# The bias of the adaptive modulation: by a matmul from twelve rows, or by an add from one padded row

## The edit

The bias becomes a single row on partition 9 of a zeroed tile `bada` of 128 partitions, and is added while the product is copied out of PSUM; the selecting matrix gets ones in row 9, so that the second matmul brings it to each output row. The matmuls from `b12` go. The bias of each unit has a transfer of its own on the sync queue, and the product of a unit waits for it. The first two weight halves are issued after the first six ring tiles instead of before them. `relin` and `relrow` shrink from 128 partitions (16 copies of each head) to 8, and `relrow_d` is written from those 8.

```diff
-        b12 = at("b12", [NADA, 512], A(132.5))
+        bada = at("bada", [P, 4, 512], A(132.5))
-        relin = at("relin", [P, NREL], A(135))
-        relrow = at("relrow", [P, P - 1 + BAND], A(124))
+        relin = at("relin", [H, NREL], A(127))
+        relrow = at("relrow", [H, P - 1 + BAND], A(124))
...
-            return s[f"ada_in{h % 2}"], 32 + 16 * (h // 2 + 1)
+            return s[f"ada_in{h % 2}"], 48 + (32 if h % 2 == 0 else 16) * (h // 2 + 1)
...
+            def ada_bias(u, signal):
+                sp.dma_start(bada[BIASROW:BIASROW + 1, u % 4, :],
+                             bass.AP(b_ada.tensor, b_ada.offset + u * 512, [[512, 1], [1, 512]])).then_inc(signal, 16)
...
             for u in range(NFIRST):
                 for i in range(2):
                     sp.dma_start(afirst[u][:, 4 * i:4 * i + 4, :], ada_cols(4 * i, u)).then_inc(s[f"ada_in{u}"], 16)
+            sp.wait_ge(s["consts"], 2)
+            for u in range(NFIRST):
+                ada_bias(u, s[f"ada_in{u}"])
...
                     sp.dma_start(ahalf[h % 2][:], ada_cols(4 * (h % 2), u)).then_inc(s[f"ada_in{h % 2}"], 16)
-
-            ada_halves(0, 2)
+                    if h % 2 == 0:
+                        sp.wait_ge(s["mod_sb"], u - 3)
+                        ada_bias(u, s["ada_in0"])
...
                 if u == NSLOT:
-                    ada_halves(2, 11)
+                    ada_halves(0, 11)
...
+            nc.gpsimd.memset(bada[:], 0.0).then_inc(s["consts"], 1)
...
-            pool.dma_start(relin[:], bass.AP(rel_bias.tensor, rel_bias.offset, [[NREL, H], [0, RREP], [1, NREL]])
-                           ).then_inc(s["rel_in"], 16)
+            pool.dma_start(relin[:], rel_bias[0]).then_inc(s["rel_in"], 16)
...
-            pool.dma_start(relrow_d.rearrange("h (r c) n -> (h r) c n", r=RREP),
-                           relrow[:].unsqueeze(1).to_broadcast([P, P // RREP, P - 1 + BAND])
+            pool.dma_start(relrow_d, relrow[:].unsqueeze(1).to_broadcast([H, P, P - 1 + BAND])
                            ).then_inc(s["rel_out"], 16)
...
-            act.dma_start(b12[:], b_ada[0].rearrange("(u n) -> u n", n=512)).then_inc(s["c_in"], 16)
...
+            link(V.tensor_tensor(sumsel[:], sumsel[:], ident[:, BIASROW:BIASROW + 1].to_broadcast([P, 32]), ALU.max))
...
-                V.tensor_copy(modc[:, u % 2, :], ps[:, (4 if u < 7 else 0) + u % 2, :]).then_inc(s["mod_sb"], 1)
+                V.tensor_tensor(modc[:, u % 2, :], ps[:, (4 if u < 7 else 0) + u % 2, :], bada[:, u % 4, :],
+                                ALU.add).then_inc(s["mod_sb"], 1)
...
             def modulation(u):
-                pe.wait_ge(s[f"ada_in{u}"], 32)
+                pe.wait_ge(s[f"ada_in{u}"], 48)
...
-                mm(out, ident[0:NADA, u:u + 1].to_broadcast([NADA, n]), b12[:], start=True, stop=False)
-                mm(out, sumsel[:, 0:n], modc[:, u % 2, :], start=False, stop=True).then_inc(s["bc_ps"], 1)
+                mm(ps[0:n, (6 if u < 7 else 2) + u % 2, :], sumsel[:, 0:n], modc[:, u % 2, :], start=True, stop=True
+                   ).then_inc(s["bc_ps"], 1)
...
-                    mm(ps[:, 6 + side, :], ident[0:NADA, u:u + 1].to_broadcast([NADA, P]), b12[:], start=True, stop=False)
-                    last = mm(ps[:, 6 + side, :], spread[:, side, :], modc[:, u % 2, :], start=False, stop=True)
+                    last = mm(ps[:, 6 + side, :], spread[:, side, :], modc[:, u % 2, :], start=True, stop=True)
```

More of the change, by code:

```diff
@@ L177, in build @@
         kk = at("kk", [P, 2, DA], A(144))
-        NADA = 6 * D // 512
-        RREP = P // H
-        relin = at("relin", [P, NREL], A(135))
-        relrow = at("relrow", [P, P - 1 + BAND], A(124))
+        relin = at("relin", [H, NREL], A(127))
+        relrow = at("relrow", [H, P - 1 + BAND], A(124))
         c_sb = at("c_sb", [SEQS + 1, D], A(124))
         modc = at("modc", [P, 2, 512], A(128.5))
-        b12 = at("b12", [NADA, 512], A(132.5))
+        bada = at("bada", [P, 4, 512], A(132.5))
         mod9 = at("mod9", [SEQS + 1, 512], A(106))
@@ L333, in cols @@
             return [w[:, 0:4, c * n:(c + 1) * n], w[:, 4:8, c * n:(c + 1) * n]]
+        NADA = 6 * D // 512
         NFIRST = 4
         NHALF = 2 * (NADA - NFIRST)
+        BIASROW = SEQS + 1
         IN_NORM = 6
@@ L719, in _ @@
             act.dma_start(c_sb[0:SEQS, :], c_sample).then_inc(s["c_in"], 16)
-            act.dma_start(b12[:], b_ada[0].rearrange("(u n) -> u n", n=512)).then_inc(s["c_in"], 16)
             act.dma_start(c_sb[SEQS:SEQS + 1, :], c_prompt).then_inc(s["c_in"], 16)
             vec_all(act, g1[:], norm1_g, D, s["mods1"])
-            act.wait_ge(s["c_in"], 48)
+            act.wait_ge(s["c_in"], 32)
             nc.scalar.activation(c_sb[:], c_sb[:], ACT.Silu).then_inc(s["c_in"], 1)
@@ L736, in _ @@
                     nc.scalar.copy(shift1[:, side, u * 512:(u + 1) * 512], bank(6 + side)).then_inc(s["bc_sb"], 1)
-            act.wait_ge(s["consts"], 2)
+            act.wait_ge(s["consts"], 3)
             highs = [0]
@@ L1057, in _ @@
             n = P - 1 + BAND - 4 * P
-            V.tensor_copy(relrow[:, 4 * P:], bass.AP(relin, n, [[NREL, P], [-1, n]])).then_inc(s["rel_sb"], 1)
+            V.tensor_copy(relrow[:, 4 * P:], bass.AP(relin, n, [[NREL, H], [-1, n]])).then_inc(s["rel_sb"], 1)
             for u in range(2, 4):
@@ L1339, in _ @@
             dve.wait_ge(s["rconst"], 1)
-            dve.wait_ge(s["consts"], 2)
+            dve.wait_ge(s["consts"], 3)
             def b3(x2, n):
@@ L1537, in _ @@
             pe.wait_ge(s["consts"], 1)
-            pe.wait_ge(s["c_in"], 49)
+            pe.wait_ge(s["c_in"], 33)
             n = SEQS + 1
@@ L1567, in modulation_rows @@
                 pe.wait_ge(s["bc_sb"], max(8, u + 3))
-                out = ps[0:n, (6 if u < 7 else 2) + u % 2, :]
-                mm(out, ident[0:NADA, u:u + 1].to_broadcast([NADA, n]), b12[:], start=True, stop=False)
-                mm(out, sumsel[:, 0:n], modc[:, u % 2, :], start=False, stop=True).then_inc(s["bc_ps"], 1)
+                mm(ps[0:n, (6 if u < 7 else 2) + u % 2, :], sumsel[:, 0:n], modc[:, u % 2, :], start=True, stop=True
+                   ).then_inc(s["bc_ps"], 1)
             rows_at = {4: 7, 6: 8, 8: 9, 10: 10, 12: 11}
@@ L1885, in _ @@
             router_t(NT - 1)
-            pe.wait_ge(s["consts"], 2)
+            pe.wait_ge(s["consts"], 3)
             pe.wait_ge(s["ranks"], 1)
```

## The program it belongs to

```python
mod = silu(c) @ w_ada + b_ada          # 9 rows x 6144, in 12 units of 512 columns
shift1, scale1, gate1, shift2, scale2, gate2 = split(mod, 6)
h = rmsnorm(x) * (1 + scale1) + shift1
...
s = s + rel_bias[:, clip(q_pos - k_pos, -128, 128) + 128]
```

## Baseline

| | before |
|---|---|
| median time | 1764.16 us |
| the profiled execution: time, span | 1777.24 us, 1775.6 us |
| TensorE busy | 1606.4 us (90%) |
| VectorE busy | 946.7 us (53%) |
| ScalarE busy | 751.2 us (42%) |
| mean granted TensorE clock | 0.945 |
| DMA moved | 363.95 MB |

### Its profile

One profiled execution on the slowest core, in us unless ns is written; L12 is line 12 of the kernel. 1 busy time (PEld: TensorE's weight loads), 2 busy tenths in 40 slices (PEclk: granted clock), 3 DMA queues, 4 the chain that ended last, 5 costly groups with the idle time before them and its releaser, 6 DMA issues.

```text
span 1775.6 us, 22810 instructions
## 1 busy us (share of the span) xinstructions
PE 1606.4 (90%) x8777; PEld 1334.4 (75%) x8777; DVE 946.7 (53%) x1105; ACT 751.2 (42%) x877; POOL 229.4 (13%) x258
## 2 busy tenths in 40 slices
PE   5779999888899999999998992599999999999977
PEld 1257886656799899999997871488888888888853
DVE  1541013774212632222225547488888888988857
ACT  0331123764210221211122222177787777878753
POOL 2000103500000000000000004112121211111013
PEclk7679999999899999999998995699999999999988
DMA  9646423306511102211136321399999999999957
GB/s 332 194 140 202 141 69 127 129 1 236 187 36 45 39 22 71 68 54 50 54 93 211 128 105 74 135 414 398 393 395 388 404 390 400 389 400 395 404 198 286
DMA packets 144939, 363.95 MB, mean 205 GB/s; under 512 B 11907, under 2 KB 70307, under 8 KB 128354
## 3 DMA queue, kind: packets, MB, share of 16 engines
q1 hardware_dynamic: 121416, 289.69, 44.3%
q0 software_dynamic: 18512, 55.71, 9.1%
q10 hardware_dynamic: 4938, 17.51, 2.4%
HBM read 324.42 MB, written 47.89 MB: 210 GB/s over the span
## 4 chain that ended last, share of the span: by engine, by line
PE 77%; DMA 9%; DVE 9%; issue 3%; ACT 2%; SPq 0%; DVEq 0%; ACTq 0%; POOL 0%; PEldq 0%; POOLq 0%
PE ps L1586 13%; PE ps L1588 12%; PE ps L1587 12%; PE ps L1914 5%; PE ps L1915 5%; PE ps L1921 5%; DMA mraw<-in_w_e_down_dram 5%; PE ps L1941 3%; PE ps L1942 3%; PE ps L1949 3%; PE ps L1719 2%; PE ps L1548 1%; PE ps L1697 1%; PE ps L1709 1%; DMA afirst<-in_w_ada_dram 1%
## 5 line engine op out<-in xcount | busy, mean ns | idle before, releaser
L1074 DVE TENSOR_TENSOR mlo<-mraw,mhi 128x2048 fp32r<-128x2048 f32 x188 | 425.1, 2289 | 69.3 <-ACT mhi L940 69.1
L940 ACT CAST mhi<-mraw 128x2048 fp32r<-128x2048 f32 x192 | 360.8, 1915 | 102.2 <-DMA mraw<-in_w_e_down_dram 99.7
L1586 PE MATMUL ps<-hTh,ring_r 128*128 128x384 f32 x864 | 294.3, 341 | 8.2 <-DVE Y L1252 4.0
L1588 PE MATMUL ps<-hTh,ring_r 128*128 128x384 f32 x864 | 292.4, 338 | 0.0
L1587 PE MATMUL ps<-hTl,ring_r 128*128 128x384 f32 x864 | 292.3, 338 | 0.0
L1914 PE MATMUL ps<-mhi,xTh 128*128 128x512 f32 x512 | 204.1, 399 | 2.6 <-DVE xTl L1074 2.4
L1915 PE MATMUL ps<-mhi,xTl 128*128 128x512 f32 x512 | 201.1, 393 | 0.0
L1586 PEld LDWEIGHTS ps<-hTh,ring_r 128*128 128x128 f32 x864 | 164.8, 191 | 19.8 <-issue 9.2
L1587 PEld LDWEIGHTS ps<-hTl,ring_r 128*128 128x128 f32 x864 | 164.8, 191 | 0.0
L1588 PEld LDWEIGHTS ps<-hTh,ring_r 128*128 128x128 f32 x864 | 164.6, 191 | 0.0
L1074 DVE TENSOR_TENSOR ring_r<-ring_f,ring_r 128x1024 fp32r<-128x1024 f32 x56 | 68.2, 1224 | 141.8 <-ACT ring_r L745 141.5
(11 more groups left out here) (310 smaller groups left out, 2435.7 us busy)
## 6 DMA issues: line engine op xcount, KB each, us to landing
mraw<-in_w_e_gate_dram SPq DMA_DIRECT2D x64, 1024.0 KB, 10.4
mraw<-in_w_e_up_dram SPq DMA_DIRECT2D x64, 1024.0 KB, 10.4
mraw<-in_w_e_down_dram SPq DMA_DIRECT2D x64, 1024.0 KB, 11.6
ring_f<-in_w_in_dram SPq DMA_DIRECT2D x80, 256.0 KB, 4.5
ahalf<-in_w_ada_dram SPq DMA_DIRECT2D x16, 1024.0 KB, 5.4
y_d<-yy ACTq DMA_DIRECT2D x32, 512.0 KB, 7.4
y_d<-zrow POOLq DMA_DIRECT2D x68, 128.0 KB, 2.1
afirst<-in_w_ada_dram SPq DMA_DIRECT2D x8, 1024.0 KB, 18.2
```

The lines of the kernel that those rows point to most:

```text
L940: nc.scalar.copy(mhi[j][:], mraw[j][:]).then_inc(s["gu_hi" if j < 4 else "d_hi"], 1)
L1074: V.tensor_tensor(out, value, high.bitcast(F32), ALU.subtract).then_inc(sig, 1)
L1586: mm(out, xh, wh, start=start, stop=False)
L1588: return mm(out, xl, wh, start=False, stop=stop)
```

## Forecast, written ahead of the run

It placed the effect in the first 200 of 1764 us, on a chain through the first modulation weights, TensorE and later weight halves, with TensorE full from 115 us. -19 + 12 + 4 = -3 us gave 1761 us, range 1750 to 1771.

## Timing with the edit

Change in run time: +0.96%.

| | before | after |
|---|---|---|
| median of five runs | 1764.16 us | 1783.77 us |
| range of the five | 1760.19 to 1777.24 | 1778.84 to 1786.24 |
| ratio to before, 95% interval | | 1.0096 (1.0069 to 1.0124) |
| the profiled execution: time, span | 1777.24, 1775.6 | 1777.34, 1775.7 |
| TensorE busy | 1606.4 us | 1572.1 us |

The kernel became slower, by about 1%. The ratio is not the quotient of the two medians (1.0111), since more executions than these five are on record, 21 of after from 1777.34 to 1793.16 us. What they show is where the work moved.

What follows compares the result with a forecast made beforehand.

Steps and rivals of the forecast that it cites:

- -19 for the bias matmuls that go: Adaptive modulation: removing the twelve-row bias matmuls saves 12.6 us in the spread form and about 7 in the row form.
- +12 for a first product that waits for its bias row: Start of modulation: TensorE's unbroken stretch starts 8.7 us later, and the first unit's product adds 3.6 us.
- +4 for writing the relative-bias rows from 8 partitions: Relative-bias write beside weight-half loads: fewer DMA engines may carry it, so a load waits longer, +4 us (0 to 10).
- The slow case, "half the engines, twice the time": Relative-bias write: half the engines, twice the time, two halves held; +15 us in place of +4, giving 1772 us.
- 34.5 was expected: Sync queue: the bias row, issued behind eight weight transfers (8.4 MB), lands near 34.5 us and TensorE starts there.
- The head: Stretch up to the normalisation's first tile: called even, the bias matmuls' saving and the late start taken together.
- The first halves behind the ring tiles: Weight loads: issuing the first halves behind the ring tiles costs nothing, as they are used only at 68 us.
- VectorE's add in place of a copy: Copying the product out: the add is a copy with one more operand, taken as free.

Runs made afterwards that it cites:

- the kernel with 16 rows: The kernel after, with the relative-bias rows on 16 partitions (two copies of each head) instead of 8: 1765.06 us, ratio to before 0.9977 (0.9939 to 1.0015).

## Looking back

### Why the prediction was wrong

It said 1761 us (1750 to 1771) from -19 for the bias matmuls that go, +12 for a first product that waits for its bias row, and +4 for writing the relative-bias rows from 8 partitions. Measured: 1783.77 us, a ratio of 1.0096 (1.0069 to 1.0124).

- **The main cause, and the step that failed: the relative-bias rows written from 8 partitions, taken at +4 us (0 to 10).** It costs about 26 us. With those rows alone put back on 128 partitions the kernel took 1757.91 us, 25.9 us less than after, and ran at 0.9945 of before (0.9921 to 0.9969). With those rows alone narrowed in the kernel before, it took 1802.66 us against 1768.72 (1.0219, interval 1.0175 to 1.0264). The wait was named rightly: the write holds up the loads of the halves of the modulation weights (1024 KB each), on which TensorE waits. The size was not. The 3068 KB landed after 67.4 us instead of 17.3, and TensorE stood idle for the halves and the bias rows queued behind them for 33.3 us instead of 9.3; with the rows back on 128 partitions it was 15.0.
- **The slow case, "half the engines, twice the time", 1772 us, was too mild for the same reason.** The engines were busy to about a half indeed, but the write took four times as long. Engines are not its limit: from the same 8 neighbouring partitions, two transfers that kept nearly all engines busy moved 52 GB/s against 49; from 8 partitions sixteen apart, half of the engines moved 97 GB/s, as 16 neighbours did with all of them (99). So the limit lies in what neighbouring source partitions share on the way out. The Trainium skill, SBUF — State Buffer, section on the DMA port swizzle, says that DMA bandwidth depends on how many of 16 ports the partitions reach, at 27.2 GB/s a port; by its formula partitions 0 to 7 reach 2 ports (an estimate of 54 GB/s), 0 to 15 reach 4 (109), and those eight sixteen apart also 4. The measured 49, 99 and 97 agree with it within about a tenth. The Trainium skill, DMA: Bandwidth & Descriptors, section on why a DMA increments its semaphore by 16, has a transfer run on the largest number of engines up to 16 that divides the outermost dimension of both sides, 8 here; the busy share of 45% in the trace agrees.
- **The bias matmuls (-19) and the late start (+12), together -7: their sum came out, the two parts were not separated.** Without the narrow write the rest of the change takes 0.55% off before, some 10 us of 1764. The first product started at 35.30 us, with the bias row, where 34.5 was expected (its own proportion, 8.4 of 8.87 MB in 36 us, gives 34.1). The head, up to the first tile of the normalisation, was called even; in the traces that tile reached TensorE at 57.33 us (after) and 59.50 (with the rows on 128 partitions), against 66.53 in before. Some of that is the clock and not the change: in before the granted clock was 0.61 from 30 to 45 us, while the kernel that differs from it only in the 8 rows, and has the same program for TensorE there, had 1.00 and its first tile at 61.79 us.
- **The start that waits for the bias row is a real cost, but at the end a smaller one than +12.** With the four bias rows on the scalar queue, so that they land ahead of the weights, the kernel with 128 rows took 1751.58 us instead of 1757.91, 6.3 us less. Its first tile came 11.6 us sooner.
- **The first halves behind the ring tiles, and VectorE's add in place of a copy, taken as free:** the traces agree, the first half is used at 58.42 us without a wait, and the add takes 0.69 us as the copy did. Neither was run by itself.
- **Still open:** why the medians put the narrow write at 34 us in before and at 26 in after. The traces put it at about the same. From the first tile of the normalisation to the start of the attention's scores, the 8 rows add 18.6 us in before (224.6 to 243.2) and 20.6 in after (217.3 to 237.9), and TensorE's idle time for halves grows by 19.5 and 18.3 us. Of before with 8 rows one of the two fast runs was profiled (1789.02 us); what four more runs near 1804 us spent was not traced. Also open is the long spread of the kernel with 16 rows, 1753.16 to 1778.13 us.

### What to carry to other kernels

Fewer source partitions did not make this transfer cheaper, since each row is written many times and the bytes stay: 17.8 us from 128 partitions, 34.4 from 16, 67.4 from 8 neighbours. Which partitions they are matters too, as eight that lay sixteen apart took 38.7. So replicated rows on chip can be worth their place. Ask of a background transfer not when its own result is needed but which transfers on the critical path are in flight beside it. And when a product waits on a new small operand, look at what stands ahead of that operand in its queue: here 2 KB behind 8 MB arrived with the 8 MB, at 35.30 us. When a trace puts a long transfer on the chain, look up how long the engine was idle for it before taking its length for the cost: 47.23 us of transfer held 10.4 us of idle TensorE.

### What was not expected of the hardware

- A write of 3068 KB from 8 neighbouring partitions ran at 49 GB/s with half of the DMA engines busy and at 52 with nearly all; from 8 partitions sixteen apart at 97 GB/s. Per packet of some 6 KB: 0.91, 1.82 and 0.43 us.
- A load that shares the engines with such a write is delayed far more than its bytes suggest: a 1024 KB half that landed 7.35 us after its issue in before, and 14.73 beside the fast write, took 26.72 us in after and 47.23 us in before with the 8 rows, while the engines were only 4 to 5 tenths busy.
- The granted clock of the head was 0.61 in one kernel and 1.00 in another between 30 and 45 us for the same TensorE program, and the two differ only in the relative-bias rows, whose write is issued later. So a difference in the head is not put down to a change by one trace alone.
